# Prompt attention: probabilities turned as two 64-row halves, values after the turns, scores last

### Which function is being tuned?

```python
logits = jnp.einsum('bnihgd,bnjhd->bnhgij', qb, kb).astype(jnp.float32) * ATTN_SCALE + bias
logits = jnp.where(valid[None, :, None, None], logits, NEG_INF)
lse = jax.nn.logsumexp(logits, axis=-1)
p = jnp.exp(logits - lse[..., None])
o = jnp.einsum('bnhgij,bnjhd->bnihgd', p.astype(v.dtype), vb).reshape(Bt, N, Hk, G, dh)
```

### What does the change do?

Each block of probabilities is turned as two blocks of 64 queries, the upper one in the upper 64 rows of the array into one PSUM bank and the lower one in the lower rows into the other bank. A group of turns now holds both heads of a pair, up to four blocks of each; ScalarE copies the upper 64 queries of both heads, and VectorE the lower ones. The turns of the reciprocals ride in the first group of a pair, or in a last group of their own. TensorE's order for pair q is: first group of q, values of q - 1, further groups of q, scores of q + 2. The turned probabilities have two buffers of a pair each instead of three of a head, and the second lies in kT_s. The parts of the diff below are, in order, the buffers, the groups, ScalarE's, VectorE's and TensorE's program. The sample's groups after the pairs keep their work; their alternation over engines and banks is now counted from the end of the pairs' groups.

```diff
-        probsT = p.sb("probsT", [P, 3, KD, P])
+        probsT = p.sb("probsT", [P, 2, KD, P])
...
+        duo_probsT = [probsT, kT_s[:, :, :, :].rearrange("p b g x -> p (b g x)")[:, 0:2 * KD * P].rearrange("p (u k c) -> p u k c", u=2, k=KD)]
...
         for q in range(DUOS):
...
+            for k in range(0, unit(2 * q)[2], 4):
+                add("probs", q, k, min(4, unit(2 * q)[2] - k), recip_of(q) if k == 0 else None)
...
+        def take_half(eng, n, copy, h):
+
+            g = groups[n]
+            eng.wait_ge(turned, n + 1)
+            at, recip_at = slice(DH * h, DH * h + DH), 0
+            if g[0] == "probs":
+                q, k, c, what = g[1:]
+                if q >= 2:
+                    eng.wait_ge(valued, q - 1)
+                ins = copy(duo_probsT[q % 2][:, :, k:k + c, at],
+                           turn[h][:, 0:2 * DH * c].rearrange("p (u k x) -> p u k x", u=2, k=c))
+                recip_at = 2 * DH * c
...
-                take_all(act, 0, "probs", 2 * q)
+                parts = groups_of("probs", q)
+                if q + 1 < DUOS:
+                    exp_unit(2 * q + 2)
+                act_take(parts[0])
+                if q + 1 < DUOS:
+                    exp_unit(2 * q + 3)
+                for n in parts[1:]:
+                    act_take(n)
...
                 if q + 1 < DUOS:
                     bias(2 * q + 2)
                     bias(2 * q + 3)
-                take_all(dve, 1, "probs", 2 * q + 1)
+                for n in groups_of("probs", q):
+                    dve_take(n)
...
+            def turn_halves(at, data, m):
+
+                for x in range(m):
+                    for h in range(2):
+                        rows = slice(DH * h, DH * h + DH)
+                        ins = nc.tensor.transpose(turn[h][:, at + DH * x:at + DH * x + DH], data[rows, P * x:P * x + P], ident[rows, rows])
+                return ins
...
+            def turn_probs(n):
+                _, q, k, c, recips = groups[n]
+                wait_taken(pe, previous[n])
+                for u in (2 * q, 2 * q + 1):
+                    pe.wait_ge(exped, u + 1)
+                    ins = turn_halves(DH * c * (u % 2), logit[:, u % 4, P * k:P * (k + c)], c)
+                if recips:
+                    ins = turn_recips(*recips, 2 * DH * c)
+                ins.then_inc(turned, 1)
...
             scores(0)
+            scores(1)
             for q in range(DUOS):
-                i, d = q // DUOS_TILE, q % DUOS_TILE
-                if q + 1 < DUOS:
-                    scores(q + 1)
-                turn_probs(2 * q)
+                parts = groups_of("probs", q)
+                turn_probs(parts[0])
                 if q:
                     values(q - 1)
-                turn_probs(2 * q + 1)
-                if d == DUOS_B:
-                    spread_recips(i, False)
-                if i and d == 1:
-                    spread_recips(i - 1, True)
+                for n in parts[1:]:
+                    turn_probs(n)
+                if q + 2 < DUOS:
+                    scores(q + 2)
             values(DUOS - 1)
```

More of the change, by code:

```diff
@@ L746, in add, with recip_of @@
             groups.append((what, *rest))
-        for q in range(DUOS):
-            for u in (2 * q, 2 * q + 1):
-                for k in range(0, unit(u)[2], 4):
-                    add("probs", u, k, min(4, unit(u)[2] - k))
-            i, d = q // DUOS_TILE, q % DUOS_TILE
-            if d == DUOS_B:
-                add("recip", i, False)
-            if i and d == 1:
-                add("recip", i - 1, True)
+        def recip_of(q):
+            i, d = q // DUOS_TILE, q % DUOS_TILE
+            if d == DUOS_B and i:
+                return i - 1, True
+            return (i, False) if d == DUOS_B + 1 else None
+        for q in range(DUOS):
+            for k in range(0, unit(2 * q)[2], 4):
+                add("probs", q, k, min(4, unit(2 * q)[2] - k), recip_of(q) if k == 0 else None)
         add("recip", QT_N - 1, True)
+        DUO_GROUPS = len(groups)
         for x in range(2):
@@ L776, in attend, with by_both, by_dve @@
         add("sout", PAIRS - 1)
+        def by_both(n):
+            return n < DUO_GROUPS
         def by_act(n):
[L780 to L784, removed]
+            return by_both(n) or (n - DUO_GROUPS) % 2 == 0
+        def by_dve(n):
+            return by_both(n) or (n - DUO_GROUPS) % 2 == 1
+        acts_upto, dves_upto = [0], [0]
         for n in range(len(groups)):
             acts_upto.append(acts_upto[-1] + by_act(n))
+            dves_upto.append(dves_upto[-1] + by_dve(n))
         def bank_key(n):
-            if groups[n][0] == "ks" and n // 2 % 2:
-                return "score", (groups[n][1] // 2 + 1) % 2, n % 2
-            return "turn", 0, n % 2
+            m = n - DUO_GROUPS
+            if groups[n][0] == "ks" and m // 2 % 2:
+                return "score", (groups[n][1] // 2 + 1) % 2, m % 2
+            return "turn", 0, m % 2
         def bank_of(n):
@@ L800, in attend @@
         for n in range(len(groups)):
-            previous.append(last_user.get(bank_key(n), -1))
-            last_user[bank_key(n)] = n
+            keys = [("turn", 0, 0), ("turn", 0, 1)] if by_both(n) else [bank_key(n)]
+            previous.append(max(last_user.get(key, -1) for key in keys))
+            for key in keys:
+                last_user[key] = n
         def wait_taken(eng, upto):
-            acts = acts_upto[upto + 1]
-            if acts:
-                eng.wait_ge(act_turned, acts)
@@ L809, in wait_taken, with group_of_recip @@
-            if upto + 1 - acts:
-                eng.wait_ge(dve_turned, upto + 1 - acts)
+            if acts_upto[upto + 1]:
+                eng.wait_ge(act_turned, acts_upto[upto + 1])
+            if dves_upto[upto + 1]:
+                eng.wait_ge(dve_turned, dves_upto[upto + 1])
+        def group_of_recip(i, window):
+            (n,) = [n for n, g in enumerate(groups) if g == ("recip", i, window) or g[0] == "probs" and g[4] == (i, window)]
+            return n
         def groups_of(*key):
@@ L813, in groups_of, with recip_parts @@
             return [n for n, g in enumerate(groups) if g[:len(key)] == key]
+        def recip_parts(window):
+            return slice(DUOS_B, DUOS_TILE) if window else slice(0, DUOS_B)
+        def take_half(eng, n, copy, h):
[9 more added lines that the diff above has]
+                recip_at = 2 * DH * c
+            else:
+                what = g[1:]
+            if what is not None:
+                i, window = what
+                if i:
+                    eng.wait_ge(heads_normed, 2 * i if window else 2 * i - 1)
+                m = DUOS_A if window else DUOS_B
+                ins = copy(recip_sb[:, recip_parts(window), at],
+                           turn[h][:, recip_at:recip_at + DH * m].rearrange("p (k x) -> p k x", k=m))
+            return ins
@@ L815, in take, with act_copy, act_take, dve_take @@
+        def act_copy(out, src):
+            return nc.scalar.activation(out, src, ACT.Copy)
+        def act_take(n):
+            take_half(nc.scalar, n, act_copy, 0).then_inc(act_turned, 1)
+        def dve_take(n):
+            take_half(nc.vector, n, nc.vector.tensor_copy, 1).then_inc(dve_turned, 1)
         def take(eng, n):
@@ L819, in take @@
             eng.wait_ge(turned, n + 1)
[L820 to L832, removed]
+            if g[0] == "ka":
                 out, src = kaT_s[:, 4 * g[1]:4 * g[1] + 4, 0:P], src[:, :].rearrange("p (b c) -> p b c", c=P)
@@ L1010, in _ @@
                 i, d = q // DUOS_TILE, q % DUOS_TILE
-                take_all(act, 0, "probs", 2 * q)
+                parts = groups_of("probs", q)
[6 more added lines that the diff above has]
+                    act_take(n)
                 if i and d == 0:
                     exp_sinks(i - 1)
-                if q + 1 < DUOS:
[L1015 to L1020, removed]
             exp_sinks(QT_N - 1)
-            take_all(act, 0, "recip", QT_N - 1, True)
+            act_take(DUO_GROUPS - 1)
             take_all(act, 0, "ka")
             act.wait_ge(sink_ready, 1)
-            act.wait_ge(turned, groups_of("probs", UNITS - 1)[-1] + 1)
+            act.wait_ge(turned, DUO_GROUPS - 1)
             for b in (0, 1):
@@ L1073, in bias @@
                 if u >= 4:
-                    dve.wait_ge(turned, groups_of("probs", u - 4)[-1] + 1)
+                    dve.wait_ge(turned, groups_of("probs", (u - 4) // 2)[-1] + 1)
                 n = P * k
@@ L1102, in invert @@
                 if i:
-                    (n,) = groups_of("recip", i - 1, window)
-                    dve.wait_ge(turned, n + 1)
+                    dve.wait_ge(turned, group_of_recip(i - 1, window) + 1)
                 nc.vector.tensor_copy(wide, recip[:, at].unsqueeze(2).to_broadcast([P, heads, DH])).then_inc(recip_made, 1)
             def norm(i, window):
-                (n,) = groups_of("recip", i, window)
```

(48 more changed lines are left out.)

### What does the profiler show before the change?

One profiled execution on the slowest core, in us unless ns is written; L12 is line 12 of the kernel. 1 busy time (PEld: TensorE's weight loads), 2 busy tenths in 40 slices (PEclk: granted clock), 3 DMA queues, 4 the chain that ended last, 5 costly groups with the idle time before them and its releaser, 6 DMA issues. The chain is left out here.

```text
span 1124.2 us, 16421 instructions
## 1 busy us (share of the span) xinstructions
PE 1041.0 (93%) x5941; PEld 854.3 (76%) x5942; DVE 594.3 (53%) x976; ACT 486.3 (43%) x760; POOL 145.5 (13%) x138
## 2 busy tenths in 40 slices
PE   4999999999899998999999589999999999999990
PEld 3779999999766656647888478888888778888880
DVE  4421351110266674444355665566499967458845
ACT  5431110111366663433333464355477745537534
POOL 0000000000200000001000023132324342323320
PEclk8999999999999998998999779999999999999995
DMA  6416121012440005776333577557899976969766
GB/s 217 131 43 263 57 57 57 2 57 79 127 152 1 1 1 168 271 281 209 113 113 118 209 281 241 194 198 264 283 380 371 376 249 244 298 209 366 249 193 252
DMA packets 95873, 207.31 MB, mean 184 GB/s; under 512 B 12560, under 2 KB 34873, under 8 KB 95787
## 3 DMA queue, kind: packets, MB, share of 16 engines
q1 hardware_dynamic: 88332, 179.89, 44.8%
q0 software_dynamic: 7488, 26.71, 8.9%
HBM read 175.75 MB, written 37.08 MB: 189 GB/s over the span
## 5 line engine op out<-in xcount | busy, mean ns | idle before, releaser
L605 PE MATMUL bank<-xT_hi,w_hi 128*128 128x384 f32 (+1 forms) x432 | 94.6, 327 | 0.0
L605 PE MATMUL bank<-xT_rest,w_hi 128*128 128x384 f32 (+1 forms) x432 | 93.9, 325 | 0.0
L605 PE MATMUL bank<-xT_hi,w_rest 128*128 128x384 f32 (+1 forms) x432 | 93.9, 325 | 0.0
L2285 PE MATMUL y<-down_hi,hidT_hi 128*128 128x512 f32 x192 | 77.1, 402 | 2.1 <-ACT hidT_hi L2132 2.1
L2250 PE MATMUL gate<-gate_hi,rowsT_hi 128*128 128x512 f32 x192 | 76.9, 400 | 0.7 <-ACT rowsT_hi L2107 0.7
L2251 PE MATMUL gate<-gate_rest,rowsT_hi 128*128 128x512 f32 x192 | 77.3, 403 | 0.0
L1919 DVE TENSOR_TENSOR down_rest<-w_down,down_hi 128x2048 fp32r<-128x2048 f32 x32 | 71.8, 2285 | 10.3 <-ACT down_hi L1914 9.4
L2251 PE MATMUL up<-up_rest,rowsT_hi 128*128 128x512 f32 x192 | 75.7, 394 | 0.0
L1919 DVE TENSOR_TENSOR gate_rest<-w_gate,gate_hi 128x2048 fp32r<-128x2048 f32 x32 | 73.0, 2282 | 4.7 <-ACT gate_hi L1914 4.7
L2250 PE MATMUL up<-up_hi,rowsT_hi 128*128 128x512 f32 x192 | 75.2, 392 | 0.0
L2286 PE MATMUL y<-down_rest,hidT_hi 128*128 128x512 f32 x192 | 75.1, 391 | 0.0
(11 more groups left out here) (319 smaller groups left out, 2108.1 us busy)
## 6 DMA issues: line engine op xcount, KB each, us to landing
w_gate<-in_w_gate SPq DMA_DIRECT2D x16, 2048.0 KB, 13.0
w_up<-in_w_up SPq DMA_DIRECT2D x16, 2048.0 KB, 13.9
w_down<-in_w_down SPq DMA_DIRECT2D x16, 2048.0 KB, 14.8
stage<-in_w_in SPq DMA_DIRECT2D x6, 1536.0 KB, 7.1
k_cache<-in_cache_b_k SPq DMA_DIRECT2D x8, 768.0 KB, 5.7
bias_scratch<-bias_one_row SPq DMA_DIRECT2D x1, 5800.0 KB
mixT<-in_x_prompt SPq DMA_DIRECT2D x8, 512.0 KB, 4.5
x<-in_x_prompt SPq DMA_DIRECT2D x8, 512.0 KB, 4.2
```

The lines of the kernel that those rows point to most:

```text
L605: ins = nc.tensor.matmul(bank[3 * (n % 2) + i][:, 0:m], w_tiles(wt, n // CH + 1)[:, k, cols], xt[:, k, c:c + m], start=(k == 0 and x == 0) ...
L2285: nc.tensor.matmul(y[j][:, :], hidT_hi[:, k, :], moe.hi["down"][half][:, k, cols], start=(k == 0), stop=False)
```

### How fast was the old version?

| | us |
|---|---|
| median of 3 runs | 1125.69 |
| range of the runs | 1123.11 to 1127.12 |
| span of the profiled execution | 1124.2 |
| TensorE matmuls busy | 1041.0 (93%) |
| VectorE busy | 594.3 (53%) |
| ScalarE busy | 486.3 (43%) |
| turns of probabilities, first to last start | 304.5 to 429.9 |

### What happened to the run time?

Run time went down by 0.81%.

The changed kernel takes 1117.41 us (median of 5 runs, 1113.02 to 1118.76) against 1126.66 us before (5 runs beside it). The ratio is 0.9919, with a 95% interval from 0.9899 to 0.9940: faster by about 9 us, between 7 and 11, which is less than 1% but clear of the noise. The profiled execution after has a span of 1116.6 us, 7.6 less than the one before (1124.2).

What follows compares the result with a forecast made beforehand. The prediction took TensorE to bound the prompt pairs: 16 us saved on changes of tile shape, nothing on turns, part lost to waits, 11 us kept. Predicted 1114 us, range 1101 to 1130.

Steps and rivals of the forecast that it cites:

- TensorE sets the pace of the prompt pairs: In the prompt pairs, 335 to 431 us, TensorE is busy 90.09 of 96 us, VectorE 62.88 and ScalarE 60.83.
- A turn costs the same, because its weight load limits it and a half turn loads as many columns: Turns of probabilities: about 0.107 us per block, whole or as two halves; halved turns would give 14 us more.
- Two changes of tile shape less in each of 40 pairs save 16 us: Between scores, turns and values: four changes become two per pair, at 0.2 us each, 16 us over 40 pairs.
- About 5 us of the gain are lost to waits for copies and to VectorE: A pair's second turn waits for both copying engines, a few tenths per long pair; of 16 us, 11 are kept.
- If the two tiles did not overlap, a block would cost 0.107 us more and the kernel would end at 1140 us: Slower, chance 0.22: 64-row loads of turns do not overlap, 30 us over 276 blocks, less 16; ends about 1140 us.

### Why the total was near although its three terms were off

The main cause of the measured 9 us is the half turns: two 64-row tiles turn at once, and a 128x128 block costs TensorE about 0.06 us instead of 0.107. TensorE's time in turns (from the start of a row of turns to the start of the next work, waits taken off) falls from 47.7 to 28.5 us over the prompt pairs, which take 122.0 us from the first scores to the last values instead of 129.9. With whole turns put back in the otherwise changed kernel, TensorE's time in turns rises from 28.5 to 42.6 us and the kernel takes 1124.3 us, 7 of the 9 us lost again. With half turns kept but both put in one tile, it rises to 44.4 us, and the pairs take 129.6 us instead of 122.0, as with whole turns (129.3).

Step by step:

- *TensorE sets the pace of the prompt pairs.* Right for the kernel before: it was busy for 121.70 of 129.94 us. After the change it no longer holds in the long pairs (those with more than four blocks per head), where TensorE waits up to 2.25 us at a time.
- *A turn costs the same, because its weight load limits it and a half turn loads as many columns.* This step failed, by 14 to 16 us of TensorE's time. The prediction took the distance of 0.107 us between turns for the time of a 128-column load, because other matmuls that stream only 32 columns repeat at that distance. But their loads have records of 192 ns (median) and the turns' loads 140 ns, both at a granted clock of 1.00, so one could not stand for the other. Here are the turns' loads (ns min/median/max) before and after:

```profile
L1227 PEld LDWEIGHTS turn<-ident,logit x276: 137/140/143, 304.5 to 429.9; 128*128 128x128 f32 x138
L1270 PEld LDWEIGHTS turn<-ident,logit x552: 134/138/227, 305.6 to 422.8; 64*128 64x128 f32 x184
```

  The load kept its 128 columns and its record, and still the distance fell to 0.062 us in one tile, so the load did not set it. The streamed columns fit, 128 before and 64 now; the rows fell from 128 to 64 as well, and no run changes one without the other. Two tiles together put a half turn out every 0.029 us. The Trainium skill has this in TensorEngine Tiling (Array Packing), Key Properties: different tiles can execute loads and matmuls in parallel. The trace agrees, with 0.52 us for fourteen loads in two tiles against 1.01 for fifteen in one. What the prediction had in mind, the changes of shape saved and the turns about as dear as before, is nearest to the run with both halves in one tile: its 129.6 us for the pairs are 0.3 us less than before, and not 11.
- *Two changes of tile shape less in each of 40 pairs save 16 us.* The mechanism is there, the size was not. From the start of eight long matmuls of scores to the first turn, the change included, it took 1.92 us before:

```profile
413.65 1.99 PE L1216 MATMUL score<-KT,mixT 64*128 64x512 f32 x8
415.57 1.09 PE L1227 MATMUL turn<-ident,logit 128*128 128x128 f32 x8
```

  It takes 1.82 us now that both have the 64-row shape (402.18 to 404.00 in the changed kernel's trace): 0.10 us, not 0.2. At that size 80 changes would be 8 us. What they are worth in sum can be estimated where turns cost about the same. With whole turns put back, the new order still saves one change in each of the 28 narrow pairs, and TensorE needs 2.2 us less than before for turns, scores and values together (122.0 to 119.8). With half turns in one tile, which saves all 80, it needs 3.0 us less (119.0). Both have a stretch of scores at the lower clock that cost about 1.5 us, and the sixteen half turns of one tile take 0.05 us more than eight whole ones, so my estimate for the changes is some 4 to 7 us of TensorE's time.
- *About 5 us of the gain are lost to waits for copies and to VectorE.* The place was right, the size was less than half. TensorE's waits grew by 9.8 us, from 8.8 to 18.6, and after waits of 1.77 and 2.25 us two stretches of scores ran at a lower clock and took 3.26 and 3.59 us instead of 1.77 and 1.99, another 3.1 us. Two things in the working were off. It set two bias passes and a copy on VectorE against a full group of turns and a long pair's values, 2.6 us of TensorE work; but the first long pair of a tile has only a narrow pair's values between its two groups, and it is there that TensorE waited for 1.15, 1.52, 1.77 and 2.25 us, 6.7 of the 10.8 us of waits for copies. And it took the turns at their old length: with whole turns put back in the otherwise changed kernel the waits were 10.3 us in all, only 1.4 more than before, so most of the growth came with the faster turns. What stands behind the waits is not the copies' place alone but VectorE's bias passes with the exponentials behind them: copies moved ahead of them made the kernel 3 us slower (1120.8 us), with the wait moved to the scores, and 12.3 us of extra bias passes made it 18 us slower (1135.3 us). No run shortened the bias passes, so how much a shorter chain would give back is open. The Trainium skill's page TensorEngine Tiling (Array Packing), section PSUM Bottleneck, warns that tiling speeds up TensorE and not the emptying of PSUM; here it is the bias pass over the scores, which empties their bank, rather than the copy of the turns, that TensorE's waits hang on.
- *If the two tiles did not overlap, a block would cost 0.107 us more and the kernel would end at 1140 us.* The tiles do overlap. Even where they cannot, with both halves in one tile, sixteen half turns took 1.07 us where eight whole ones took 1.02, so this price was far too high as well.

So the forecast of 11 us saved, 1114 us, came from 16 us of changes, nothing from turns and 5 us lost. The runs show some 4 to 7 us of changes, 14 to 16 from turns, and about 13 lost to waits and clock. Each of the three errors is about as large as the whole gain or larger, and they cancelled: that the total came near was luck. What bounds the gain is VectorE's chain in the long pairs, which the prediction had priced at a few tenths of a microsecond per long pair.

### What carries over to other kernels?

Turning a 128x128 block of fp32 as two 64-row halves into two banks nearly halved TensorE's time for it here (0.107 to 0.06 us), with the two row tiles fed in alternation or four turns at a time; in one row tile alone it gained nothing. Before taking one group's distance as the price of another's load, compare the length of their records: 192 against 140 ns told the two apart here. And once one engine is made faster, ask which chain of the others it meets next; of the 18 us by which TensorE's busy time fell, 8 came off the kernel's time, and moving the copies ahead of the bias passes did not get more.

### What did the runs show of the hardware?

- A wait of TensorE can cost more than its length. Stretches of the changed kernel (busy us and records of PE, PEld, DVE, ACT and POOL, then the granted clock, the DMA share and GB/s):

```profile
374.90:377.30 2.40, 0.63 (x14) 0.54 (x14) 1.77 (x5) 2.21 (x4) 0.00 (x0) 0.94 0.01 3
377.30:380.40 3.10, 3.10 (x14) 1.43 (x12) 0.56 (x1) 0.90 (x4) 0.00 (x0) 0.50 0.02 5
380.40:383.40 3.00, 2.35 (x46) 2.03 (x42) 2.71 (x5) 1.66 (x4) 0.00 (x0) 1.00 0.00 0
404.90:407.20 2.30, 0.13 (x4) 0.00 (x0) 2.27 (x5) 1.74 (x4) 0.00 (x0) 1.00 0.00 0
407.20:411.25 4.05, 3.98 (x25) 2.17 (x26) 0.69 (x1) 1.69 (x4) 0.00 (x0) 0.58 0.00 0
411.25:413.50 2.25, 2.25 (x48) 2.18 (x46) 2.06 (x3) 0.79 (x1) 0.00 (x0) 1.00 0.03 7
```

  After waits of 1.77 and 2.25 us the granted clock was 0.50 and 0.58, the lower of its two levels (1.2 instead of 2.4 GHz) for all or most of a stretch of 3.10 and 4.05 us in which TensorE had full work; eight matmuls of scores took 3.59 us there and 1.99 at full clock. Not every such wait is followed by it: in the same kernel the scores took 1.99 us after a wait of 1.88 us, and what decides it no run here shows. With 12.3 us of extra bias passes on VectorE, TensorE's waits grew by 8.3 us and its own work, which was the same, took 8.1 us more, at a granted clock of 0.90 over the pairs instead of 0.97.
- Two row tiles turn side by side also when four turns of each are issued in a row: fifteen loads took 0.57 us, against 1.01 with all of them in one tile, and the kernel was as fast as with the tiles in alternation (1115.2 and 1117.4 us).
- Loads of 128 columns for a turn have records of about 140 ns whether 128 or 64 rows are loaded (140 before, 138 after), while those of the scores, 64 rows by 128 columns, have 186 ns.
